# Down-projection matmuls between the last chunk pairs of the up-projection, in a streaming-encoder layer on eight cores

## The chip, the cores and the metric

The kernel runs on eight cores of one Trainium2 chip. Each core computes one of the eight sequences of the batch, with the same program and without talking to the others. The metric is the device time of the slowest core, in microseconds.

## The reference

One encoder layer, for each sequence of 16 meta tokens and 4096 tokens of width 1024. A token mixer joins a pooling branch and an eight-head latent attention that is causal by chunks of 64 tokens; a gated feed-forward part with a short causal convolution follows. What the change touches is that second part and the attention that runs beside it:

```
def conv_ffn(h, w_up, conv_w, conv_b, w_down):
    L = h.shape[1]
    a = h @ w_up                                   # 1024 -> 2 x 2816
    ap = jnp.pad(a, ((0, 0), (CONV_W - 1, 0), (0, 0)))
    c = ap[:, 0:L] * conv_w[0]
    for k in range(1, CONV_W):                     # width 3, per channel
        c = c + ap[:, k:k + L] * conv_w[k]
    c = c + conv_b
    gate, up = jnp.split(c, 2, axis=-1)
    return (jax.nn.silu(gate) * up) @ w_down       # 2816 -> 1024
...
        sc = jnp.where(mask[None, None], sc, neg)
        p = jax.nn.softmax(sc, axis=-1).astype(v.dtype)
        outs.append(jnp.einsum('bhqk,bkhd->bqhd', p, v[:, :ke]))
...
        h = layer_norm(ALPHA * h + t, ln1_g[i], ln1_b[i])
        f = conv_ffn(h, w_ffn_up[i], ffn_conv_w[i], ffn_conv_b[i], w_ffn_down[i])
        h = layer_norm(ALPHA * h + f, ln2_g[i], ln2_b[i])
```

## The kernel before

The sequence is cut into eight tiles of 512 tokens, numbered 0 to 7 here. Weights and activations of the matmuls are bf16, sums are f32. The program of each engine is written out by hand, and engines meet by semaphores; a table from an earlier build tells each wait its count.

For each tile i there is a *period* that does two things at once: the feed-forward part of tile i and the attention of tile i + 1. Ahead of it stand the input projections of tile i + 1, behind it the merge of tile i + 1 (gates, branch projections, output projection). The order within a period is a list of tokens that `stage_order` makes, and all engines walk through the same list:

- First the up-projection: 22 chunk pairs (jc = 0 to 21), each pair two branches (gate, up) of eight matmuls (L592) into one PSUM bank each. There are eight banks, taken in turn by `bank()`; a bank is free again when VectorE has done its last convolution step on it (key `cw0`). For each branch ScalarE does the third tap and the bias (L811), VectorE the other two taps (L1101, then L1104); then ScalarE's silu (L817) and VectorE's product (L1118) write chunk jc of the hidden activations to `sb_arena` (key `glu`). Behind pair 1 stands `front2`, the query, key and value projections of tile i + 1.
- Then the down-projection (L608), in two halves of the output: 22 chunks (kc) times four blocks of 128 tokens (s) per half, accumulated in four banks, 4 to 7. VectorE adds each finished block to the residual (L1136).
- From token 356 (`first`) on, attention is spread among the down matmuls in proportion (`weight`, three times as dense at the turn of the halves): score (L501) into banks 2 and 3 in turn, exp by ScalarE (L766), value (L521) into banks 0 and 1, and per head the reciprocal and product (L1029, L1032). Tile i + 1 has 8 x (5 + 4(i + 1)) scores: 72 in the period of tile 0, 264 in that of tile 6. The third score needs the bank of the first, and a value needs its exp.
- Marks put other work of VectorE at token numbers: pooling sums (`window`), and the norm of the input of tile i + 2 (`xstat`, `xnorm`, `xcast`).
- At the token ("down", 0, 0, 3) ScalarE does the last silu and VectorE the last product and four normalization steps of the residual, `residual_l1` (L895).

In tile 0 the same up-projection also treats the 16 meta tokens: one more bank (key `hold`, L585) and 16 small matmuls ahead of each pair. The last tile has no attention beside it, and does the second half of its down-projection block by block. Weights come by SyncE's queue into six slots, in the order in which TensorE uses them.

Of the kernel before, what the change touches and what calls it, by code (L numbers as in the profile page):

```python
# [18 lines left out]
NFC = 22  # L19
# [113 lines left out]
def stage_order(i, NT):  # L133


    dense = [("up", jc, br, kc) for jc in range(NFC) for br in range(2) for kc in range(8)]
    dense += [("down", 0, kc, s) for kc in range(NFC) for s in range(4)]
    if i < NT - 1:
        dense += [("down", 1, kc, s) for kc in range(NFC) for s in range(4)]
    else:  # L140
        dense += [("down", 1, kc, s) for s in range(4) for kc in range(NFC)]
    more = i + 1 < NT
    attn = list(attn_order(i + 1)) if more else []
    first, last = 356, len(dense) - 8
    weight = [(3.0 if 440 <= n < 444 else 1.0) if first <= n < last else 0.0 for n in range(len(dense))]
    total = sum(weight)
    marks = {}
    if more:
        marks[2 * 16] = [("front2",)]
        for g in range(4):  # L150
            marks[360 + 28 * g] = [("window", g)]
    if i + 2 < NT:
        for s in range(4):
            marks.setdefault(366 + 34 * s, []).append(("xstat", s))
            marks.setdefault(374 + 34 * s, []).append(("xnorm", s))
            marks.setdefault(396 + 34 * s, []).append(("xcast", s))
    out, credit, a = [], 0.0, 0
    for n, tok in enumerate(dense):
        out += marks.get(n, [])
        out.append(tok)  # L160
        credit += weight[n] * len(attn) / total
        while a < len(attn) and (credit >= a + 1 or n == last):
            out.append(attn[a])
            a += 1
    return out
# [27 lines left out]
def build_once(NT, table, strict):  # L193
# [17 lines left out]
    with st:  # L211
# [88 lines left out]
        S = Signals(nc, st, table[0] if table else {}, strict)  # L300
# [24 lines left out]
        def tensor_program(pe):  # L325
# [246 lines left out]
            def period(i):  # L572
                down_bank, wd = {}, {}
                banks.start(0, 8, 2 if i == 0 and NT > 1 else 0)
                for tok in ORDER[i]:
                    if tok == ("down", 0, 0, 0):
                        banks.span(4, 8)
# [21 lines left out]
                    elif tok[0] == "down":  # L599
                        half, kc, s = tok[1:]  # L600
                        if kc == 0:
                            down_bank[s] = bank(("res2", i, s, half))
# [4 lines left out]
                        b = down_bank[s]  # L607
# [52 lines left out]
        def scalar_program(act):  # L660
# [159 lines left out]
            def period(i):  # L820
                for tok in ORDER[i]:
# [5 lines left out]
                    elif tok == ("down", 0, 0, 3):  # L827
# [44 lines left out]
        def vector_program(dve):  # L872
# [248 lines left out]
            def period(i):  # L1121
                for tok in ORDER[i]:
# [5 lines left out]
                    elif tok[0] == "down" and tok[2] == 0 and tok[3] == 3 and tok[1] == 0:  # L1128
# [352 lines left out]
```

## Time and profile before

| | us |
|---|---|
| median of 3 runs | 2948.18 |
| lowest, highest | 2829.94, 3008.71 |
| profiled execution | 2829.65 |
| its span, slowest core | 2828.1 |
| TensorE busy | 2349.6 (83%) |
| VectorE busy | 1786.7 (63%) |
| ScalarE busy | 1476.8 (52%) |
| spans of the eight cores | 2807.4 to 2828.1 |

The span goes from the first to the last instruction of the slowest core, and the profile is of that core. PE is TensorE, DVE VectorE, ACT ScalarE. A matmul of 512 columns is shown with the time from its start to the end of its results (0.38 us at full clock), and the next starts before that end; the distance of starts tells the pace. The granted clock (PEclk) is a share of 2.4 GHz, and 0.5 is the lower level, 1.2 GHz.

### The profile page before, as it was taken

The numbers are of one execution on the slowest core, as the hardware profiler recorded it, in microseconds if no ns is written. First come the engines' busy times: TensorE is split into PE (matmuls) and PEld (weight loads), VectorE is DVE, ScalarE is ACT, GpSimd is POOL, SyncE is SP. The second block draws the span as 40 slices with busy tenths as digits, with TensorE's granted clock in tenths as the row PEclk, the third lists the DMA queues.
The fourth block names the chain that finished last, engine by engine and source line by source line (L and its number), as shares of the span: only waits on it lengthen the run. The fifth ranks groups of instructions, "written<-read, shape, count | busy, mean of one in ns | idle before, by whom it ended". The sixth has DMA issues, their size and how long they took to land.

```text
span 2828.1 us, 42097 instructions; the slowest of 8 cores (2807.4 to 2828.1 us)
## 1 busy us (share of the span) xinstructions
PE 2349.6 (83%) x11008; PEld 993.5 (35%) x11008; DVE 1786.7 (63%) x2499; ACT 1476.8 (52%) x2914; POOL 255.2 (9%) x506
## 2 busy tenths in 40 slices
PE   0442389999989998999899998998989989799796
PEld 0210144434433443344333442334423344233342
DVE  2542257876886787577865686456854478422786
ACT  0241126543665366725585357844578545787151
POOL 1110102211000100010000000010000010000100
PEclk9855699999989998999899998999989999899998
DMA  9999744445534553554355553654534445232542
GB/s 151 160 129 156 121 153 149 129 147 196 173 116 134 201 167 100 170 187 152 104 151 154 171 168 95 154 176 129 174 94 134 147 164 170 77 98 84 179 147 85
DMA packets 127151, 406.04 MB, mean 144 GB/s; under 512 B 15456, under 2 KB 22880, under 8 KB 126064
## 3 DMA queue, kind: packets, MB, share of 16 engines
q1 hardware_dynamic: 100448, 291.55, 34.4%
q0 software_dynamic: 22848, 104.25, 16.8%
q10 hardware_dynamic: 3632, 7.56, 1.1%
q8 instruction: 105, 1.72, 0.3%
q14 instruction: 118, 0.97, 0.1%
HBM read 386.95 MB, written 75.76 MB: 164 GB/s over the span
## 4 chain that ended last, share of the span: by engine, by line
PE 49%; DVE 21%; issue 12%; ACT 7%; DMA 5%; another core or an unknown queue 4%; POOL 1%; DVEq 1%; ACTq 0%; POOLq 0%; SPq 0%
PE ps L351 18%; PE ps L501 8%; PE ps L608 8%; DVE sb_cc L1101 8%; PE ps L521 7%; DVE sb_cc L1104 5%; ACT sb_pt L766 5%; PE ps L565 4%; PE ps L592 3%; DVE sb_rec L1029 2%; DMA sb_wslot<-wtb 2%; DMA sb_consts<-consts 2%; PE ps L363 1%; DVE sb_cn L945 1%
## 5 line engine op out<-in xcount | busy, mean ns | idle before, releaser
L766 ACT ACTIVATE sb_pt<-ps 128x512 bf16<-128x512 f32 (+3 forms) x1216 | 677.1, 562 | 129.3 <-PE ps L501 82.7
L592 PE MATMUL ps<-sb_hTh,sb_wslot 128*128 128x512 bf16 x2816 | 615.1, 379 | 1.6 <-DVE sb_hTh L1093 1.2
L608 PE MATMUL ps<-sb_wslot,sb_arena 128*128 128x512 bf16 x1408 | 504.9, 391 | 36.9 <-DVE sb_cc L1104 32.0
L1029 DVE RECIPROCAL sb_rec<-ps 64x512 f32<-64x512 f32 x64 | 215.0, 3359 | 388.1 <-PE ps L521 387.1
L351 PE MATMUL ps<-sb_hTx,sb_wslot 128*128 128x512 bf16 (+1 forms) x1664 | 409.9, 397 | 23.6 <-ACT sb_hTx L676 20.2
L592 PEld LDWEIGHTS ps<-sb_hTh,sb_wslot 128*128 128x128 bf16 x2816 | 273.9, 98 | 334.0 <-issue 11.7
L501 PE MATMUL ps<-sb_qa,sb_kslot 96*128 96x512 bf16 x896 | 350.7, 392 | 37.6 <-ACT sb_pt L766 23.9
L521 PE MATMUL ps<-sb_pt,sb_kslot 128*128 128x512 bf16 x896 | 345.9, 386 | 0.0
L811 ACT ACTIVATE sb_cc<-ps,sb_consts 128x512 f32<-128x512 f32 x352 | 272.4, 774 | 137.6 <-DVE sb_arena L1118 100.2
L1104 DVE SCALAR_TENSOR_TENSOR sb_cc<-ps,sb_consts,sb_cc 128x510 f32<-128x510 f32 x352 | 263.3, 748 | 38.0 <-DVE sb_cc L1101 1.8
L1101 DVE SCALAR_TENSOR_TENSOR sb_cc<-ps,sb_consts,sb_cc 128x511 f32<-128x511 f32 x352 | 262.7, 746 | 31.7 <-ACT sb_cc L811 31.3
L351 PEld LDWEIGHTS ps<-sb_hTx,sb_wslot 128*128 128x128 bf16 (+1 forms) x1664 | 164.7, 101 | 234.2 <-issue 65.4
L788 ACT ACTIVATE sb_cc<-ps,sb_consts 128x512 f32<-128x512 f32 x128 | 88.0, 688 | 253.2 <-PE ps L351 238.5
L817 ACT ACTIVATE sb_cc<-sb_cc 128x512 f32<-128x512 f32 x176 | 110.9, 630 | 183.2 <-DVE sb_cc L1110 183.1
L608 PEld LDWEIGHTS ps<-sb_wslot,sb_arena 128*128 128x128 bf16 x1408 | 138.0, 99 | 156.9 <-issue 75.0
L501 PEld LDWEIGHTS ps<-sb_qa,sb_kslot 96*128 96x128 bf16 x896 | 87.4, 98 | 270.0 <-issue 251.5
L1217 POOL TENSOR_SCALAR sb_stat<-sb_stat 128x1 f32<-128x1 f32 (+1 forms) x98 | 52.4, 535 | 1205.4 <-DVE sb_stat L879 1203.6
L1043 DVE SCALAR_TENSOR_TENSOR sb_cc<-sb_cc,ps 128x512 f32<-128x512 f32 x128 | 84.7, 683 | 82.7 <-PE ps L351 80.0
L1118 DVE TENSOR_TENSOR sb_arena<-sb_cc 128x512 bf16<-128x512 f32 x176 | 120.0, 682 | 11.6 <-ACT sb_cc L817 11.6
L521 PEld LDWEIGHTS ps<-sb_pt,sb_kslot 128*128 128x128 bf16 x896 | 88.3, 99 | 78.6 <-issue 10.8
L565 PE MATMUL ps<-sb_wslot,sb_arena 128*128 128x512 bf16 x512 | 113.1, 379 | 1.6 <-DVE sb_arena L1050 1.6
L895 DVE SCALAR_TENSOR_TENSOR sb_htm<-sb_htm,sb_stat,sb_lnbc 128x1024 f32<-128x1024 f32 x68 | 85.3, 1281 | 21.3 <-POOL sb_stat L1220 17.1
(154 smaller groups left out, 2259.1 us busy)
## 6 DMA issues: line engine op xcount, KB each, us to landing
sb_wslot<-wtb SPq DMA_DIRECT2D x432, 512.0 KB, 4.0
wtb<-wts POOLq DMA_DIRECT2D x54, 512.0 KB, 50.6
sb_kslot<-kvv SPq DMA_DIRECT2D x96, 256.0 KB, 4.6
sb_kslot<-kvk SPq DMA_DIRECT2D x96, 192.0 KB, 3.8
out<-sb_htm POOLq DMA_DIRECT2D x32, 512.0 KB, 6.0
res<-sb_xr POOLq DMA_DIRECT2D x28, 512.0 KB, 4.8
sb_htm<-res POOLq DMA_DIRECT2D x28, 512.0 KB, 7.4
sb_xr<-x POOLq DMA_DIRECT2D x26, 512.0 KB, 7.0
```

The lines of the kernel that those rows point to most:

```text
L351: ins = pe.matmul(ps[b][0:lhsT(i).shape[1], 0:Tt], lhsT=lhsT(i), rhs=rhs(i), start=i == 0, stop=i == n - 1)
L501: pe.matmul(ps[b][0:M, n0:Tt], lhsT=K, rhs=qa[0:96, h * T + n0:h * T + Tt], start=True, stop=True).then_inc(*S.up("pe_scored", ("s", j, k)))
L521: pe.matmul(ps[o][:, n0:Tt], lhsT=V, rhs=pt[k % NP][0:M, n0:Tt], start=first, stop=last).then_inc(*S.up("pe_valued", ("pv", j, k)))
L565: ins = pe.matmul(ps[b][0:R, :], lhsT=mg, rhs=wo[kc // 4][:, (kc % 4) * 512:(kc % 4 + 1) * 512], start=kc == 0, stop=kc == 7)
L592: ins = pe.matmul(ps[b][:, :], lhsT=wu[:, kc * 256 + br * 128:kc * 256 + (br + 1) * 128], rhs=hTh[:, kc * T:(kc + 1) * T], start=kc == 0, ...
L608: ins = pe.matmul(ps[b][:, :], lhsT=arena[:, kc * T + s * 128:kc * T + (s + 1) * 128], rhs=wd[kc // 4][:, (kc % 4) * 512:(kc % 4 + 1) * 51 ...
L766: act.activation(out=p[0:M, n0:Tt], in_=ps[2 + k % 2][0:M, n0:Tt], func=AF.Exp, scale=ATTN_SCALE).then_inc(*S.up("act_exped", sig))
L811: act.activation(out=c[:, 0:T], in_=p[:, :], func=AF.Identity, bias=cst(C_CB + ch), scale=cst(C_CW + 88 + ch)).then_inc(*S.up("act_conv", ...
L1029: dve.reciprocal(out=rec[0:64, 0:Tt], in_=o[64:128, 0:Tt]).then_inc(*S.up("dve_attn", ("rec", j, h)))
L1101: dve.scalar_tensor_tensor(out=c[:, 1:T], in0=p[:, 0:T - 1], scalar=cst(C_CW + 44 + ch), in1=c[:, 1:T], op0=ALU.mult, op1=ALU.add).then_in ...
L1104: dve.scalar_tensor_tensor(out=c[:, 2:T], in0=p[:, 0:T - 2], scalar=cst(C_CW + ch), in1=c[:, 2:T], op0=ALU.mult, op1=ALU.add).then_inc(*S. ...
L1118: dve.tensor_tensor(out=arena[:, jc * T:(jc + 1) * T], in0=cv[d][:, 0:T], in1=cv[4 + d][:, 0:T], op=ALU.mult).then_inc(*S.up("dve_glu", (" ...
```

## The change

`stage_order` puts a part of the first half's down-projection into the up-projection. In tiles 0 to 6 two chunks (eight matmuls) stand behind each of pairs 18, 19, 20 and 21; in the last tile one chunk (four matmuls) stands behind each pair from 4 on. What is left of the half follows after pair 21. `spot` is the token number at which that rest begins and `turn` that of the second half; attention now begins four tokens behind `spot`, and the marks are counted from it. The last silu, the last product and `residual_l1` stand at a token of their own, ("last",), two tokens behind `spot`. The accumulators are now bank 4 + s by number (`swap`, which waits for whoever emptied the bank last), and from the first down matmul on up pairs take turns in banks 0 to 3. The number of instructions of each kind stays.

```diff
-    dense = [("up", jc, br, kc) for jc in range(NFC) for br in range(2) for kc in range(8)]
-    dense += [("down", 0, kc, s) for kc in range(NFC) for s in range(4)]
+    head = {jc: 1 for jc in range(4, NFC)} if i == NT - 1 else {18: 2, 19: 2, 20: 2, 21: 2}
+    dense, k = [], 0
+    for jc in range(NFC):
+        dense += [("up", jc, br, kc) for br in range(2) for kc in range(8)]
+        n = head.get(jc, 0)
+        dense += [("down", 0, kc, s) for kc in range(k, k + n) for s in range(4)]
+        k += n
+    spot = len(dense)
+    dense += [("down", 0, kc, s) for kc in range(k, NFC) for s in range(4)]
+    turn = len(dense)
...
-    first, last = 356, len(dense) - 8
-    weight = [(3.0 if 440 <= n < 444 else 1.0) if first <= n < last else 0.0 for n in range(len(dense))]
+    first, last = spot + 4, len(dense) - 8
+    weight = [(3.0 if turn <= n < turn + 4 else 1.0) if first <= n < last else 0.0 for n in range(len(dense))]
...
-            marks[360 + 28 * g] = [("window", g)]
+            marks[spot + 6 + 28 * g] = [("window", g)]
...
-            marks.setdefault(366 + 34 * s, []).append(("xstat", s))
-            marks.setdefault(374 + 34 * s, []).append(("xnorm", s))
-            marks.setdefault(396 + 34 * s, []).append(("xcast", s))
+            marks.setdefault(spot + 10 + 30 * s, []).append(("xstat", s))
+            marks.setdefault(spot + 18 + 30 * s, []).append(("xnorm", s))
+            marks.setdefault(spot + 36 + 30 * s, []).append(("xcast", s))
+    marks.setdefault(spot + 2, []).insert(0, ("last",))
...
                     if tok == ("down", 0, 0, 0):
-                        banks.span(4, 8)
+                        banks.span(0, 4)
...
                         if kc == 0:
-                            down_bank[s] = bank(("res2", i, s, half))
+                            for key in banks.swap(4 + s, ("res2", i, s, half)):
+                                pe.wait_ge(*S.at(key))
...
-                        b = down_bank[s]
+                        b = 4 + s
...
-                    elif tok == ("down", 0, 0, 3):
+                    elif tok == ("last",):
                         silu(i, NFC - 1)
...
-                    elif tok[0] == "down" and tok[2] == 0 and tok[3] == 3 and tok[1] == 0:
+                    elif tok[0] == "last":
                         product(i, NFC - 1)
                         residual_l1(i)
```

TensorE before, in the period of tile 3: the last pair (21) fills banks ps2 and ps3 and the first down matmuls follow, then attention. L592 is an up matmul, L608 a down matmul, L501 a score, and the names in brackets are the semaphores waited for.

```order
L592 MATMUL ps3<-sb_hTh,sb_wslot3 128x512 x7
L608 MATMUL ps4<-sb_wslot4,sb_arena 128x512 [waits s_dve_conv,s_weights_in4,s_dve_glu]
L608 MATMUL ps5<-sb_wslot4,sb_arena 128x512 [waits s_dve_conv]
L608 MATMUL ps6<-sb_wslot4,sb_arena 128x512 [waits s_dve_conv]
L608 MATMUL ps7<-sb_wslot4,sb_arena 128x512 [waits s_dve_conv]
L608 MATMUL ps4<-sb_wslot4,sb_arena 128x512 [waits s_dve_glu]
L501 MATMUL ps2<-sb_qa,sb_kmeta 16x512 [waits s_dve_rope,s_act_query,s_act_key,s_dve_ones,s_dve_conv]
L608 MATMUL ps5<-sb_wslot4,sb_arena 128x512
L501 MATMUL ps3<-sb_qa,sb_kslot2 128x512 [waits s_past_keys_in2,s_dve_conv]
L501 MATMUL ps2<-sb_qa,sb_kslot2 128x512 [waits s_act_exped]
```

TensorE now, same tile, from the two branches of pair 18 (ps4, ps5) to the start of pair 19 (L601 is the up matmul now, L618 the down matmul).

```order
L601 MATMUL ps4<-sb_hTh,sb_wslot4 128x512 x7
L601 MATMUL ps5<-sb_hTh,sb_wslot4 128x512 [waits s_dve_conv]
L601 MATMUL ps5<-sb_hTh,sb_wslot4 128x512 x7
L618 MATMUL ps4<-sb_wslot0,sb_arena 128x512 [waits s_dve_conv,s_weights_in0,s_dve_glu]
L618 MATMUL ps5<-sb_wslot0,sb_arena 128x512 [waits s_dve_conv]
L618 MATMUL ps6<-sb_wslot0,sb_arena 128x512 [waits s_dve_conv]
L618 MATMUL ps7<-sb_wslot0,sb_arena 128x512 [waits s_dve_conv]
L618 MATMUL ps4<-sb_wslot0,sb_arena 128x512 [waits s_dve_glu]
L618 MATMUL ps5<-sb_wslot0,sb_arena 128x512
L618 MATMUL ps6<-sb_wslot0,sb_arena 128x512
L618 MATMUL ps7<-sb_wslot0,sb_arena 128x512
L601 MATMUL ps0<-sb_hTh,sb_wslot5 128x512 [waits s_weights_in5,s_dve_conv]
```

The four first down matmuls, which wait for the convolution, moved from behind pair 21 to behind pair 18, and the first two of them go to the banks that pair 18 itself fills; pairs 19 to 21 stand behind them.

TensorE now, in the last tile, around the end of the up-projection: the second branch of pair 21, the five chunks of the first half that follow it (the rows that repeat are left out), and the first matmul of the second half, into ps4.

```order
L601 MATMUL ps3<-sb_hTh,sb_wslot3 128x512 x7
L618 MATMUL ps4<-sb_wslot5,sb_arena 128x512 [waits s_dve_glu]
...
L618 MATMUL ps4<-sb_wslot2,sb_arena 128x512 [waits s_dve_glu]
L618 MATMUL ps5<-sb_wslot2,sb_arena 128x512
L618 MATMUL ps6<-sb_wslot2,sb_arena 128x512
L618 MATMUL ps7<-sb_wslot2,sb_arena 128x512
L618 MATMUL ps4<-sb_wslot4,sb_arena 128x512 [waits s_dve_residual,s_weights_in4]
```

Before, all 22 chunks of the half stood there; now 17 of them stand ahead, between the pairs.

## Rows read from the trace of the kernel before

**Rows 1.** The page, its first line.

```profile
span 2828.1 us, 42097 instructions; the slowest of 8 cores (2807.4 to 2828.1 us)
```

**Rows 2.** Timeline, PE, tile 2: start, length, instruction, idle before.

```profile
1035.75 42.25 PE L592 MATMUL ps<-sb_hTh,sb_wslot 128*128 128x512 bf16 x195
...
1077.91 0.38 PE L608 MATMUL ps<-sb_wslot,sb_arena 128*128 128x512 bf16 x1
...
1079.81 0.38 PE L608 MATMUL ps<-sb_wslot,sb_arena 128*128 128x512 bf16 x1 [1.52 <-DVE sb_cc L1104]
...
1089.68 0.59 PE L501 MATMUL ps<-sb_qa,sb_kmeta 96*16 96x512 bf16 x1 [4.86 <-DVE sb_cc L1104]
...
1094.75 0.58 PE L501 MATMUL ps<-sb_qa,sb_kslot 96*128 96x512 bf16 x1 [2.37 <-ACT sb_pt L766]
...
1098.76 0.63 PE L521 MATMUL ps<-sb_pt,sb_kslot 128*128 128x512 bf16 x1
1099.18 0.63 PE L501 MATMUL ps<-sb_qa,sb_kslot 96*128 96x512 bf16 x1
...
1101.28 0.38 PE L521 MATMUL ps<-sb_pt,sb_kslot 128*128 128x512 bf16 x1
```

**Rows 3.** Timeline, DVE, tile 2: last convolution steps of pairs 18 and 21.

```profile
1078.92 0.75 DVE L1104 SCALAR_TENSOR_TENSOR sb_cc<-ps,sb_consts,sb_cc 128x510 f32<-128x510 f32 x1
...
1090.90 0.75 DVE L1104 SCALAR_TENSOR_TENSOR sb_cc<-ps,sb_consts,sb_cc 128x510 f32<-128x510 f32 x1
```

**Rows 4.** Windows view: stretch, length, busy (instructions) by engine, PEclk, DMA.

```profile
1078.00:1101.00 23.00, 10.23 (x24) 2.68 (x23) 20.33 (x32) 11.90 (x22) 1.36 (x4) 0.56 0.04 12
```

**Rows 5.** Timeline, ACT, exps of tile 2, then of tile 6.

```profile
1094.02 1.06 ACT L766 ACTIVATE sb_pt<-ps 16x512 bf16<-16x512 f32 x2
...
1098.69 0.60 ACT L766 ACTIVATE sb_pt<-ps 128x512 bf16<-128x512 f32 x1 [0.68 <-PE ps L501]
...
1102.25 1.25 ACT L766 ACTIVATE sb_pt<-ps 128x512 bf16<-128x512 f32 x2 [0.40 <-PE ps L501]
...
2503.30 7.01 ACT L766 ACTIVATE sb_pt<-ps 128x512 bf16<-128x512 f32 x11 [0.22 <-PE ps L501]
```

**Rows 6.** Windows view, attention stretches of tiles 0 to 4 and 6.

```profile
535.00:607.00 72.00, 67.93 (x297) 28.01 (x298) 63.69 (x64) 44.63 (x103) 9.58 (x16) 0.91 0.52 156
808.00:893.00 85.00, 82.06 (x366) 33.82 (x366) 64.02 (x65) 63.76 (x136) 9.69 (x16) 0.96 0.49 145
1094.00:1196.00 102.00, 98.94 (x431) 38.70 (x431) 63.38 (x64) 82.40 (x168) 9.45 (x15) 0.96 0.50 144
1398.00:1516.00 118.00, 113.81 (x494) 44.65 (x494) 63.90 (x64) 101.19 (x199) 9.56 (x16) 0.97 0.49 138
1718.00:1857.00 139.00, 133.02 (x560) 49.46 (x560) 64.19 (x65) 120.56 (x232) 10.74 (x16) 0.97 0.50 132
...
2421.00:2602.00 181.00, 171.37 (x689) 61.61 (x689) 46.22 (x41) 158.33 (x297) 0.45 (x1) 0.97 0.35 92
```

**Rows 7.** Timeline, last tile: two rows of PE, two of DVE.

```profile
2685.91 71.06 PE L592 MATMUL ps<-sb_hTh,sb_wslot 128*128 128x512 bf16 x328 [1.16 <-DVE sb_hTh L1093]
...
2790.34 9.87 PE L608 MATMUL ps<-sb_wslot,sb_arena 128*128 128x512 bf16 x45 [0.41 <-DVE sb_htm L1136]
...
2688.89 0.75 DVE L1101 SCALAR_TENSOR_TENSOR sb_cc<-ps,sb_consts,sb_cc 128x511 f32<-128x511 f32 x1 [3.33 <-ACT sb_cc L811]
...
2704.06 0.75 DVE L1104 SCALAR_TENSOR_TENSOR sb_cc<-ps,sb_consts,sb_cc 128x510 f32<-128x510 f32 x1
```

**Rows 8.** Timeline, tile 0: three rows of PE, one of DVE.

```profile
519.66 3.61 PE L592 MATMUL ps<-sb_hTh,sb_wslot 128*128 128x512 bf16 x16
...
523.52 3.61 PE L592 MATMUL ps<-sb_hTh,sb_wslot 128*128 128x512 bf16 x16
...
531.15 0.56 PE L501 MATMUL ps<-sb_qa,sb_kmeta 96*16 96x512 bf16 x1 [2.72 <-DVE sb_cc L1104]
...
532.37 0.75 DVE L1104 SCALAR_TENSOR_TENSOR sb_cc<-ps,sb_consts,sb_cc 128x510 f32<-128x510 f32 x1
```

More of the change, by code:

```diff
@@ L572, in period @@
             def period(i):
-                down_bank, wd = {}, {}
+                wd = {}
                 banks.start(0, 8, 2 if i == 0 and NT > 1 else 0)
```

## The prediction

> **What bounds the kernel now.** I read the page first [rows 1]: 2828.1 us from the first to the last instruction, 2829.65 us for the execution that was profiled. The median of the three runs shown is 2948.18 us and the lowest 2829.94 us, so the profile stands at the lowest of them and 118 us under the median. The sum is made against 2829.65 and forecasts a run like the profiled one.
>
> Then the timeline of the place that the diff touches, the end of the up-projection in tile 2. TensorE runs the up matmuls without a break: 195 in 42.25 us [rows 2], 0.217 us each, so a chunk pair of 16 takes 3.47 us. VectorE's last convolution step of pair 18 starts at 1078.92 and that of pair 21 at 1090.90 [rows 3], so a pair takes it 3.99 us, and it has no gap. So TensorE gets ahead by half a microsecond a pair and eight banks let it. When its last up matmul is done (1077.9), VectorE is only finishing pair 18 of 0 to 21; it ends the last convolution at 1090.90 + 0.75 = 1091.65, almost 14 us later. TensorE pays for its lead now: waits of 1.5 us for the banks of pairs 18 and 19 and 4.86 us ahead of the first score, and then matmuls at 0.43 us instead of 0.217 until 1101.28 [rows 2]. Over 1078 to 1101 the granted clock is 0.56 [rows 4], mostly the lower of its two levels, 1.2 of 2.4 GHz.
>
> What waits behind this is ScalarE: its first exp is at 1094.02, and by 1102.25 it has done seven tiles of probabilities, 1.28 us apart where TensorE is at half clock [rows 5]. Undisturbed it does one in 7.01/11 = 0.64 us.
>
> Last, the attention stretch of each tile 0 to 6, from the first exp on, in one table, of whose seven rows that of tile 5 is left out [rows 6]. A single exp is busy for 0.60 of its 0.64 us [rows 5], so each ScalarE instruction carries some 0.04 us besides. ScalarE's floor is its busy time plus 0.04 per instruction; TensorE's is its count by 0.217:
>
> tile 0: 72 us long; ScalarE 49, TensorE 64. Tile 1: 85; 69, 79. Tile 2: 102; 89, 93. Tile 3: 118; 109, 107. Tile 4: 139; 130, 121. Tile 5: 159; 150, 135. Tile 6: 181; 170, 149.
>
> So TensorE sets the pace of tiles 0 and 1, tile 2 and 3 are mixed, and ScalarE sets that of tiles 4 to 6. This decides what moved down matmuls are worth: 30 of them cost 6.5 us of TensorE in the stretch, and nothing where ScalarE is the longer one.
>
> **The change, tiles 1 to 6.** It adds and removes no instruction. It puts eight down matmuls behind each of pairs 18 to 21 and fixes their accumulators to banks 4 to 7. The order shows that banks 4 and 5 are those that pair 18 itself has just filled. Before, TensorE met these two after pair 21, now right after pair 18, three pairs earlier.
>
> 1. The wait. Pair 18 ends at 1077.9 - 48 x 0.217 = 1067.5. VectorE frees bank 5 at 1078.92 + 0.75 = 1079.7, and the matmul that waits for it stands at 1079.81 today [rows 2, 3]; nothing ahead of it on VectorE changes, so it stands there again. TensorE thus idles for 12.1 us but for one matmul. Queued behind that wait is the up-projection of pairs 19 to 21, and VectorE and ScalarE wait for that.
>
> 2. The refill. From 1079.81 to the end of pair 21's second branch are 7 + 16 + 8 + 16 + 8 + 16 = 71 matmuls, 15.4 us at 0.217. After the idle time the clock is low; in the rows matmuls stand densely from 1094.75 on, 0.43 apart, and are back at 0.217 by 1101.28, some 6 us [rows 2], so I charge 14 matmuls at 0.43, 3.0 us more. No other wait is on the way: banks 0 to 3 are free in time. Pair 21 ends at 1098.2.
>
> 3. The conversion. In the last tile the first pair shows what lies between the end of a branch's eight matmuls (2685.91 + 8 x 0.217 = 2687.64) and VectorE's start on it (2688.89): 1.3 us [rows 7]. VectorE's two steps take 0.85 and 0.75. The last convolution is done at 1098.2 + 1.3 + 1.6 = 1101.1, where it was 1091.65: **9.4 us later**, and the first exp with it, at 1103.4.
>
> 4. What comes back. By then TensorE's clock is up, so the 0.64 us per exp lost today over the first seven (1102.25 - 1094.02 - 7 x 0.64 = 3.7 us) is not lost. But the third score needs the first exp, so TensorE idles for some 2 us between its last down matmul and that exp; I charge 1.2 us for this (between nothing and the whole 3.7) and book 2.5 us back.
>
> 5. Thirty fewer down matmuls in the stretch: 6.5 us where TensorE sets the pace. Over the larger floor, and less the 3.7 us, the stretches of tiles 2 to 6 still have 5 to 7 us on top, whatever the density of down matmuls. I leave this 5 us where it is. Tile 2 then falls from 98 to ScalarE's 89 + 5: 4 us back. Tile 3 gives 0.5, tiles 4 to 6 nothing, and tile 1, where TensorE's floor falls to 73 and ScalarE's is 69, 5 of the 6.5. VectorE is busy 64 us of 85 or more there, so its late start is covered.
>
> Tile 1: 9.4 - 2.5 - 5 = +1.9. Tile 2: +2.9. Tile 3: +6.4. Tiles 4 to 6: +6.9 each, 20.7. Together +31.9.
>
> **Tile 0** has three banks a pair (the meta tokens' product takes one), and a pair lasts 3.86 us (519.66 to 523.52) [rows 8], near VectorE's 3.99. Its four accumulators fall on banks last used by pairs 16 and 17, so the wait behind pair 18 is some 1.2 us. VectorE's last convolution, 532.37 + 0.75 = 533.1 today [rows 8], then ends at about 536, 2.8 us late. In return the 2.72 us wait ahead of the first score and the slow clock behind it [rows 8] go, and 6.5 us of matmuls leave a stretch where TensorE is the pace. That would be 7 us; but VectorE is busy for 63.7 of its 72 us [rows 6], so I take 4 us: **-4**.
>
> **The last tile** has one chunk of four down matmuls behind each pair from 4 on. The first four wait about 1 us for bank 7 (VectorE ends pair 3 at 2704.06 + 0.75 [rows 7], TensorE is there at 2703.9). From then on a pair with its four takes 4.34 us, above VectorE's 3.99, so TensorE is the pace: 17 of them end at 2778.9. Pair 21 is convolved at 2780.9, its silu and product end at 2782.8, then come four residual steps (4.9 us, hidden under the down-projection today, bare here) and the first half's residual, 0.7. The second half, which waits for it, starts at 2788.5 where it is 2790.34 [rows 7]. The 1.8 us go to the low clock after waits of 1.4 and 4.7 us: **0**, between -3 and +2.
>
> **Sum:** 31.9 - 4 + 0 = +28, 2857.5; **I predict 2858 us**, 1.0% slower.
>
> **The rivals.** *First, more comes back (about 2840).* If the density of down matmuls hampers ScalarE's score and exp chain also in tiles 3 to 6, 3 us of their 5 us excess go too, 12 us in all: 2846, and with no refill loss (1.2 x 6) 2839. For it: the floors of tile 3 lie only 2 us apart. Against: the excess is as large in tile 6, with 0.6 down matmuls an item, as in tile 3 with one.
>
> *Second, faster (about 2810).* TensorE is the pace in all seven stretches. Then all 6.5 us return, and with the 3.7 us, each of tiles 1 to 6 gains 0.8; tile 0 gives 7, the last 3: 2829.65 - 5 - 10 = 2815, and down to about 2800 if the clock does not fall while TensorE waits behind pair 18 (3 us in six tiles less). It decides once stretches 4 to 6 shorten by over 9.4 us. Against it stand ScalarE's floors of 130, 150 and 170 us.
>
> *Third, slower by over 2% (about 2930).* The half clock holds through the refill: 71 matmuls at 0.43 in place of 14, 12 us more in each of six tiles, +72. For it: today the low clock lasts for some 20 us at this place. Against it: in all of that TensorE hardly had a dense run, and it rose some 6 us after one began [rows 2]; the refill is dense.
> The Trainium skill, "TensorE: Matmul & The Clock Gate", section "Seeing it yourself", says that the clock gate has been seen stuck at a reduced rate for over 50 us. By that the refill would never see full clock; the rows show none that lasts so long beside dense matmuls.
>
> **How the numbers follow.** Main case 0.62, first rival 0.20, second 0.11, third 0.07. The main case's terms run from +15 (VectorE's delay half absorbed) to +57 (nothing comes back in any tile, 6 x 9.4), so 2840 to 2886; with the first rival below, the range is 2828 to 2886. A measurement tells about 2% from no change, which is 2773 and 2886: faster by more needs more than even the second rival gives, 0.01; slower by more is the third rival and a little of the main case's upper edge, 0.09; within, 0.90.
>
> **What would show it.** In the changed profile's timeline of tiles 1 to 6: a wait of over 10 us on the first two down matmuls behind pair 18, ended by VectorE's second convolution step; about 14 matmuls at 0.43 behind it; VectorE idle for some 7 us between pairs 18 and 19; the first exp 9 us later than now after the tile's first up matmul; exps 0.64 apart at once; the stretch of tile 6 about 2.5 us shorter, that of tile 1 7 us. Wrong would be: no such wait, since the banks rotate otherwise; or stretches 4 to 6 that shorten by 6 us and more, since then TensorE's load and not ScalarE held them.

## The result, and the profile after

| | before | changed |
|---|---|---|
| median, us | 2841.52 | 2873.36 |
| lowest, us | 2829.94 | 2864.62 |
| profiled execution, us | 2829.65 | 2873.36 |
| its span, us | 2828.1 | 2871.8 |

Five runs of each. The changed kernel is slower: ratio 1.0122, with a 95% interval of 1.0088 to 1.0155. That is within 2%, and clear of no change. In some executions the cores of a die run at a lower mean clock (the times of 2948.18 and 3008.71 us, two of the first three of before, were such, which is why the median shown ahead of the prediction was 2948.18), and every ratio in this text leaves them out. The ratio stands for some 35 us; the two profiled executions are 43.7 us apart, since the profile of before stands at the lowest of its kernel's times and that of the changed kernel at its median.

The page of the changed kernel, first the span, as in [rows 1], then three groups (down matmuls, ScalarE's tap of the convolution, VectorE's first step):

```profile
span 2871.8 us, 42097 instructions; the slowest of 8 cores (2840.2 to 2871.8 us)
...
L618 PE MATMUL ps<-sb_wslot,sb_arena 128*128 128x512 bf16 x1408 | 478.7, 393 | 83.7 <-DVE sb_cc L1114 71.6
...
L821 ACT ACTIVATE sb_cc<-ps,sb_consts 128x512 f32<-128x512 f32 x352 | 272.7, 775 | 141.3 <-DVE sb_arena L1128 71.6
...
L1111 DVE SCALAR_TENSOR_TENSOR sb_cc<-ps,sb_consts,sb_cc 128x511 f32<-128x511 f32 x352 | 262.7, 746 | 92.0 <-ACT sb_cc L821 91.7
```

The same three groups on the page of the kernel before:

```profile
L608 PE MATMUL ps<-sb_wslot,sb_arena 128*128 128x512 bf16 x1408 | 504.9, 391 | 36.9 <-DVE sb_cc L1104 32.0
...
L811 ACT ACTIVATE sb_cc<-ps,sb_consts 128x512 f32<-128x512 f32 x352 | 272.4, 774 | 137.6 <-DVE sb_arena L1118 100.2
...
L1101 DVE SCALAR_TENSOR_TENSOR sb_cc<-ps,sb_consts,sb_cc 128x511 f32<-128x511 f32 x352 | 262.7, 746 | 31.7 <-ACT sb_cc L811 31.3
```

The down matmuls (L618) now wait 71.6 us for VectorE's last convolution step (L1114) instead of 32.0. VectorE's first step (L1111), which had 31.7 us of idle time ahead of it, now has 92.0, nearly all of it for ScalarE's tap. ScalarE in turn waits less for VectorE (71.6 us instead of 100.2), and the rest of its idle time, which is nearly all for TensorE's up matmuls, went from 37 to 70 us. Each waits for the other in turn.

Where it happens is the end of the up-projection. The timeline of PE in tile 2 of the changed kernel, which answers to [rows 2]:

```profile
1090.04 0.58 PE L618 MATMUL ps<-sb_wslot,sb_arena 128*128 128x512 bf16 x1 [10.42 <-DVE sb_cc L1114]
1091.79 3.15 PE L618 MATMUL ps<-sb_wslot,sb_arena 128*128 128x512 bf16 x7 [1.17 <-DVE sb_cc L1114]
1094.73 4.20 PE L601 MATMUL ps<-sb_hTh,sb_wslot 128*128 128x512 bf16 x16
1098.77 1.89 PE L618 MATMUL ps<-sb_wslot,sb_arena 128*128 128x512 bf16 x8
...
1105.68 3.62 PE L601 MATMUL ps<-sb_hTh,sb_wslot 128*128 128x512 bf16 x16
1109.13 2.97 PE L618 MATMUL ps<-sb_wslot,sb_arena 128*128 128x512 bf16 x13
1112.03 0.38 PE L510 MATMUL ps<-sb_qa,sb_kmeta 96*16 96x512 bf16 x1
...
1115.45 0.38 PE L510 MATMUL ps<-sb_qa,sb_kslot 96*128 96x512 bf16 x1 [2.50 <-ACT sb_pt L776]
```

Behind pair 18 TensorE waits 10.42 us for the first and 1.17 us for the second of the banks that it has just filled. Then seven down matmuls take 1094.73 - 1091.79 = 2.94 us, 0.42 apiece, and the first 16 up matmuls 4.04 us instead of 3.47: the granted clock is 0.51 from 1092 to 1096, some way into pair 19, and 1.00 from 1096 to 1114. The timeline of DVE beside it, which answers to [rows 3]:

```profile
1091.82 0.17 DVE L1120 TENSOR_TENSOR sb_cc<-sb_cc,sb_hadd 128x4 f32<-128x4 f32 x1 [0.17 <-DVE sb_cc L1114]
1098.27 0.75 DVE L1111 SCALAR_TENSOR_TENSOR sb_cc<-ps,sb_consts,sb_cc 128x511 f32<-128x511 f32 x1 [6.29 <-ACT sb_cc L821]
...
1103.46 0.75 DVE L1111 SCALAR_TENSOR_TENSOR sb_cc<-ps,sb_consts,sb_cc 128x511 f32<-128x511 f32 x1 [1.13 <-ACT sb_cc L821]
...
1108.63 0.75 DVE L1111 SCALAR_TENSOR_TENSOR sb_cc<-ps,sb_consts,sb_cc 128x511 f32<-128x511 f32 x1 [1.13 <-ACT sb_cc L821]
```

VectorE had no gap between these pairs before; now it has one of 6.29 us ahead of pair 19 and 1.13 us ahead of pairs 20 and 21, since a pair with its eight down matmuls takes TensorE 5.2 us against VectorE's 4.0. The three gaps are 8.55 us, and the first exp of this tile comes 8.7 us later. And ScalarE, which answers to [rows 5]:

```profile
1114.72 1.80 ACT L776 ACTIVATE sb_pt<-ps 16x512 bf16<-16x512 f32 x3
1117.00 0.60 ACT L776 ACTIVATE sb_pt<-ps 128x512 bf16<-128x512 f32 x1 [0.48 <-PE ps L510]
1118.28 0.60 ACT L776 ACTIVATE sb_pt<-ps 128x512 bf16<-128x512 f32 x1 [0.68 <-PE ps L510]
1119.56 0.60 ACT L776 ACTIVATE sb_pt<-ps 128x512 bf16<-128x512 f32 x1 [0.68 <-PE ps L510]
...
1121.51 1.09 ACT L776 ACTIVATE sb_pt<-ps 128x512 bf16<-128x512 f32 x2 [0.45 <-PE ps L530]
```

The first exp stands at 1114.72, 116.4 us after the tile's first up matmul; before it was 107.7. The exps are not at full pace at once: two of them still stand 1.28 us apart, behind scores at half clock, and the first seven take 1121.51 - 1114.72 = 6.79 us where they took 8.23 before.

The attention stretches from the first exp on, tiles 0 to 4 and 6, in the windows view, as in [rows 6]:

```profile
542.00:610.00 68.00, 59.56 (x269) 25.07 (x269) 62.16 (x63) 45.30 (x103) 10.03 (x16) 0.92 0.56 147
824.00:902.00 78.00, 75.59 (x333) 29.83 (x333) 63.83 (x64) 63.00 (x135) 9.59 (x16) 0.98 0.60 144
1114.00:1211.00 97.00, 91.86 (x399) 35.09 (x399) 64.20 (x65) 82.88 (x168) 9.80 (x16) 0.98 0.63 140
1428.00:1545.00 117.00, 110.07 (x463) 40.55 (x463) 64.59 (x65) 101.42 (x200) 11.12 (x16) 0.99 0.49 131
1756.00:1891.00 135.00, 128.06 (x526) 46.06 (x526) 63.88 (x64) 119.35 (x230) 10.53 (x15) 0.99 0.46 128
...
2469.00:2645.00 176.00, 166.74 (x655) 58.25 (x655) 45.98 (x41) 157.69 (x296) 0.38 (x1) 0.99 0.35 89
1089.00:1112.00 23.00, 20.79 (x85) 8.79 (x85) 13.20 (x22) 7.19 (x16) 0.00 (x0) 0.85 0.25 77
```

They are all shorter and hold 28 to 34 fewer matmuls, and the granted clock in them, which was 0.91 to 0.97, is 0.92 to 0.99. The last row is the end of the up-projection of tile 2, from the wait to the first score: 0.85, where [rows 4] has 0.56.

For the whole span I cut each core's trace at the first up matmul, the first exp and the last exp of each tile (the up stretch runs from the first up matmul to the first exp, the attention stretch to the last exp, the merge stretch from there to the next tile's first up matmul) and took the median over the six cores of each profile whose records of up matmuls are complete. In us:

| stretch | tile 0 | 1 | 2 | 3 | 4 | 5 | 6 | sum |
|---|---|---|---|---|---|---|---|---|
| up, before | 107.5 | 106.8 | 107.7 | 108.0 | 107.3 | 108.4 | 107.7 | 753.4 |
| up, changed | +3.5 | +9.4 | +8.7 | +8.7 | +8.9 | +8.3 | +8.8 | +56.3 |
| up, forecast | +2.8 | +9.4 | +9.4 | +9.4 | +9.4 | +9.4 | +9.4 | +59.2 |
| attention, before | 72.0 | 84.4 | 101.9 | 117.9 | 138.4 | 158.3 | 180.0 | 853.0 |
| attention, changed | -4.0 | -6.4 | -5.4 | -1.8 | -3.0 | -1.7 | -4.4 | -26.9 |
| attention, forecast | -6.8 | -7.5 | -6.5 | -3.0 | -2.5 | -2.5 | -2.5 | -31.3 |

The last tile, from its first up matmul to the end, went from 142.2 to 143.0. The rest, 3 us ahead of the first up matmul and 6 over the seven merge stretches, is in code that the change does not touch. (Medians of parts do not add up exactly: the median span of these six cores went up by 41.4 us, the parts by 39.)

### The profile page after: what moved, and what is told of

The parts are those of the page before. It is cut to its first block, busy times and chain, and to the rows that moved or that the text cites. A ratio compares the mean times of both kernels' runs of the same rounds, so it can differ in the third digit from the quotient of the medians.

```text
span 2871.8 us, 42097 instructions; the slowest of 8 cores (2840.2 to 2871.8 us)
## 1 busy us (share of the span) xinstructions
PE 2368.4 (82%) x11008; PEld 995.3 (35%) x11008; DVE 1788.7 (62%) x2499; ACT 1476.8 (51%) x2914; POOL 255.2 (9%) x506
## 4 chain that ended last, share of the span: by engine, by line
PE 49%; DVE 19%; issue 12%; ACT 10%; DMA 4%; another core or an unknown queue 4%; POOL 1%; DVEq 1%; ACTq 1%; POOLq 0%; SPq 0%
PE ps L360 18%; ACT sb_pt L776 8%; PE ps L618 7%; DVE sb_cc L1111 7%; PE ps L510 7%; PE ps L530 6%; PE ps L601 5%; DVE sb_cc L1114 4%; PE ps L574 3%; DMA sb_wslot<-wtb 2%; DVE sb_rec L1039 2%; DMA sb_consts<-consts 2%; PE ps L372 1%; PE ps L452 1%
## 5 line engine op out<-in xcount | busy, mean ns | idle before, releaser
L601 PE MATMUL ps<-sb_hTh,sb_wslot 128*128 128x512 bf16 x2816 | 623.8, 381 | 1.2 <-DVE sb_hTh L1103 1.2
L618 PE MATMUL ps<-sb_wslot,sb_arena 128*128 128x512 bf16 x1408 | 478.7, 393 | 83.7 <-DVE sb_cc L1114 71.6
L601 PEld LDWEIGHTS ps<-sb_hTh,sb_wslot 128*128 128x128 bf16 x2816 | 275.7, 98 | 337.2 <-issue 17.4
L510 PE MATMUL ps<-sb_qa,sb_kslot 96*128 96x512 bf16 x896 | 344.3, 384 | 36.9 <-ACT sb_pt L776 31.5
L821 ACT ACTIVATE sb_cc<-ps,sb_consts 128x512 f32<-128x512 f32 x352 | 272.7, 775 | 141.3 <-DVE sb_arena L1128 71.6
L1111 DVE SCALAR_TENSOR_TENSOR sb_cc<-ps,sb_consts,sb_cc 128x511 f32<-128x511 f32 x352 | 262.7, 746 | 92.0 <-ACT sb_cc L821 91.7
L1114 DVE SCALAR_TENSOR_TENSOR sb_cc<-ps,sb_consts,sb_cc 128x510 f32<-128x510 f32 x352 | 263.3, 748 | 38.0 <-DVE sb_cc L1111 1.8
L618 PEld LDWEIGHTS ps<-sb_wslot,sb_arena 128*128 128x128 bf16 x1408 | 139.3, 99 | 203.8 <-issue 119.4
L1128 DVE TENSOR_TENSOR sb_arena<-sb_cc 128x512 bf16<-128x512 f32 x176 | 120.1, 682 | 11.6 <-ACT sb_cc L827 11.6
L814 ACT ACTIVATE sb_halo<-ps 128x2 f32<-128x2 f32 x308 | 50.6, 164 | 125.1 <-PE ps L601 124.9
L574 PE MATMUL ps<-sb_wslot,sb_arena 128*128 128x512 bf16 x512 | 113.1, 379 | 1.6 <-DVE sb_arena L1060 1.6
```

The source lines that it names most:

```text
L510: pe.matmul(ps[b][0:M, n0:Tt], lhsT=K, rhs=qa[0:96, h * T + n0:h * T + Tt], start=True, stop=True).then_inc(*S.up("pe_scored", ("s", j, k)))
L574: ins = pe.matmul(ps[b][0:R, :], lhsT=mg, rhs=wo[kc // 4][:, (kc % 4) * 512:(kc % 4 + 1) * 512], start=kc == 0, stop=kc == 7)
L601: ins = pe.matmul(ps[b][:, :], lhsT=wu[:, kc * 256 + br * 128:kc * 256 + (br + 1) * 128], rhs=hTh[:, kc * T:(kc + 1) * T], start=kc == 0, ...
L618: ins = pe.matmul(ps[b][:, :], lhsT=arena[:, kc * T + s * 128:kc * T + (s + 1) * 128], rhs=wd[kc // 4][:, (kc % 4) * 512:(kc % 4 + 1) * 51 ...
L821: act.activation(out=c[:, 0:T], in_=p[:, :], func=AF.Identity, bias=cst(C_CB + ch), scale=cst(C_CW + 88 + ch)).then_inc(*S.up("act_conv", ...
L1111: dve.scalar_tensor_tensor(out=c[:, 1:T], in0=p[:, 0:T - 1], scalar=cst(C_CW + 44 + ch), in1=c[:, 1:T], op0=ALU.mult, op1=ALU.add).then_in ...
```

## The experiments

The theory after this result: the cost is the wait of TensorE for the pair that it has just filled, which holds up pairs 19 to 21 and starves VectorE. The rival: it is the load, 24 more matmuls between pair 18 and the end of pair 21, wherever TensorE waits. Differences below are against the same profile of before.

**Only the last tile.**

```diff
-    head = {jc: 1 for jc in range(4, NFC)} if i == NT - 1 else {18: 2, 19: 2, 20: 2, 21: 2}
+    head = {jc: 1 for jc in range(4, NFC)} if i == NT - 1 else {}
```

> The change in the last tile alone; tiles 0 to 6 keep their down matmuls behind pair 21. Theory (the cost is the wait behind pair 18 in tiles 1 to 6, the last tile is about even): the last tile, from its first up matmul to the end, 143 us as in the changed kernel against 142 before, and the whole within 3 us of the kernel before. Rival (the last tile carries a real part of the loss): its stretch over 145 us, the whole 5 us or more slower.

The times are too few for a ratio; the lowest is 2842.43 us, that of before in the same set 2828.44. In the profile the last tile takes 143.3 us, as expected, and the up stretches of tiles 1 to 6 are within 0.8 us of before. But the expectation that the whole stays within 3 us was missed: tile 0's attention stretch is 7.0 us longer, and 6.4 us stand ahead of the first up matmul, where nothing differs. The 7.0 us are put down to the marks of VectorE's other work, which this kernel too has every 30 tokens instead of every 34: in tile 0 they are all that differs, but for the place of the last silu and product by a token or two; no run moves them alone in this kernel. The waits of PE in tile 0's attention:

```profile
PE ps L618 <- DVE sb_htm L1146: 10.7, 1, 10.7
```

TensorE waits 10.7 us at the turn of the halves for VectorE's residual step; in the profile of before it is 2.9 us and in the changed one 5.7:

```profile
PE ps L608 <- DVE sb_htm L1136: 2.9, 1, 2.9
```

```profile
PE ps L618 <- DVE sb_htm L1146: 5.7, 1, 5.7
```

**All but the last tile.**

```diff
-    head = {jc: 1 for jc in range(4, NFC)} if i == NT - 1 else {18: 2, 19: 2, 20: 2, 21: 2}
+    head = {} if i == NT - 1 else {18: 2, 19: 2, 20: 2, 21: 2}
```

> The change in tiles 0 to 6 alone; the last tile does its down-projection behind pair 21 as before. Theory: all of the loss is here, 30 to 37 us slower than the kernel before: up stretches of tiles 1 to 6 (first up matmul to first exp) at 116 us against 107 to 108, attention stretches 2 to 6 us shorter. Rival: under 25 us slower, then the last tile or something that spans tiles has the rest.

Ratio 1.0122 (1.0100 to 1.0145), some 35 us and the whole loss. Up stretches of tiles 1 to 6 at 116.1 to 116.8 us, attention as in the changed kernel. The last tile takes 143.2 us here, with its down matmuls in their old places, so its part is nothing that can be measured.

**The wait alone.** The kernel before, with one wait:

```diff
+                        if (jc, br, kc) == (19, 0, 0) and 0 < i < NT - 1:
+                            pe.wait_ge(*S.at(("cw0", i, 18, 1)))
```

> The kernel before, with one wait added ahead of pair 19 in tiles 1 to 6, until VectorE has convolved pair 18; no matmul moves. Theory: TensorE resumes 12 us late, refills with 48 matmuls, 14 of them at half clock (13.4 us), so the last convolution is 4 to 5 us late, less than in the changed kernel since 24 down matmuls do not stand between the pairs; the waits at the first down matmuls vanish and the attention gains the clock back, 2 to 3 us: 8 to 18 us slower in all. Rival (the wait is harmless since VectorE has work in hand): up stretches within 1 us of 107.5 and the whole the same as before.

Ratio 1.0102 (1.0082 to 1.0123), some 29 us, where 8 to 18 were expected. PE in tile 2:

```profile
1102.00 12.51 PE L594 MATMUL ps<-sb_hTh,sb_wslot 128*128 128x512 bf16 x48 [12.40 <-DVE sb_cc L1112]
...
1121.44 0.58 PE L501 MATMUL ps<-sb_qa,sb_kslot 96*128 96x512 bf16 x1 [2.58 <-ACT sb_pt L768]
...
1123.32 0.63 PE L501 MATMUL ps<-sb_qa,sb_kslot 96*128 96x512 bf16 x1
```

The wait is 12.40 us, and the 48 up matmuls behind it take 12.3 us, 1.9 more than at full clock. The up stretches are 4.3 to 5.6 us longer, as expected. What I had not expected is that the attention gains nothing (-0.6 to +0.1 us): TensorE falls back to the low clock at the first scores (0.43 us apart from 1123.32 on), which wait 2.58 us for the first exp. That nothing comes back accounts for most of the excess over 8 to 18 us. So more than half of the 9 us per tile is the wait, and the moved matmuls are not needed to make the kernel 1% slower.

**Half the load.** The changed kernel, one chunk behind each of the four pairs:

```diff
-    head = {jc: 1 for jc in range(4, NFC)} if i == NT - 1 else {18: 2, 19: 2, 20: 2, 21: 2}
+    head = {jc: 1 for jc in range(4, NFC)} if i == NT - 1 else {18: 1, 19: 1, 20: 1, 21: 1}
```

> The changed kernel with one chunk in place of two behind each of pairs 18 to 21, so the wait behind pair 18 stays and half of the moved matmuls go. Theory (of the 9 us per tile the 24 down matmuls between pair 18 and the end of pair 21 are 4.3 beside the wait alone, 0.22 each): 12 fewer give an up stretch of 113.9 us, 2.6 us less in each of tiles 1 to 6; the attention of tiles 1 and 2 is 3 us longer, that of the others the same within 1 us: 5 to 12 us faster than the changed kernel. Rival (only the wait counts): up stretches stay at 116 us.

Ratio 1.0133 (1.0104 to 1.0162). The up stretches are 113.6 to 114.2 us where 113.9 was expected: 12 matmuls fewer, 2.6 us less. But the whole is no faster than the changed kernel, where 5 to 12 us had been expected. The attention gives it back: tile 1's is 6.9 us longer than in the changed kernel, for 16 matmuls that cost 3.5, and those of tiles 0 and 2 are 4.0 and 3.3 us longer. PE's waits in that stretch, this kernel, then the changed one:

```profile
PE ps L618 <- DVE sb_htm L1146: 4.9, 2, 2.7
```

```profile
PE ps L510 <- ACT sb_pt L776: 2.9, 3, 2.3
PE ps L530 <- ACT sb_pt L780: 0.5, 2, 0.3
```

Here TensorE waits 4.9 us at the turn, and in the changed kernel not at all. Moving tokens moves the turn and the marks against VectorE's other work. That this is worth as much as the matmuls fits the numbers, but no run moves the one without the other. In tiles 4 to 6, where ScalarE is the pace, half the load gave back 2.3, 0.8 and 2.7 us of the 3.0, 1.7 and 4.4.

**TensorE busy in place of waiting.** The changed kernel, with matmuls whose result is overwritten:

```diff
+                        if (half, kc, s) == (0, 0, 0) and 0 < i < NT - 1:
+                            for key in banks.emptied.get(6, ()):
+                                pe.wait_ge(*S.at(key))
+                            for n in range(48):
+                                pe.matmul(ps[6][:, :], lhsT=hTh[:, 0:128], rhs=hTh[:, 0:T], start=True, stop=True)
```

> The changed kernel with 48 more matmuls (10.4 us at full clock) behind pair 18 in tiles 1 to 6, into a free bank whose content the first down matmul overwrites; TensorE works instead of waiting. Theory (3 of the 9 us per tile are the half clock after the wait): the up stretch falls from 116.5 to 113.5 us, 6 tiles, so 15 to 20 us faster than the changed kernel and 14 to 20 us slower than before. Rival (the clock term is nothing, all is waiting and load): up stretches stay at 116 us.

Ratio 1.0072 (1.0044 to 1.0101), some 20 us slower than before and 14 faster than the changed kernel. PE in tile 2, then VectorE's first step of pair 19:

```profile
1073.97 10.52 PE L614 MATMUL ps<-sb_hTh 128*128 128x512 bf16 x48
...
1086.32 1.67 PE L623 MATMUL ps<-sb_wslot,sb_arena 128*128 128x512 bf16 x7 [1.52 <-DVE sb_cc L1119]
1087.83 3.62 PE L601 MATMUL ps<-sb_hTh,sb_wslot 128*128 128x512 bf16 x16
1091.28 1.89 PE L623 MATMUL ps<-sb_wslot,sb_arena 128*128 128x512 bf16 x8
...
1090.78 0.75 DVE L1116 SCALAR_TENSOR_TENSOR sb_cc<-ps,sb_consts,sb_cc 128x511 f32<-128x511 f32 x1 [4.28 <-ACT sb_cc L826]
```

The refill now runs at full clock (seven down matmuls in 1.51 us, 16 up in 3.45), and VectorE's gap ahead of pair 19 is 4.28 us instead of 6.29. The up stretch is 1.5 to 2.6 us shorter than in the changed kernel, 2.1 in the mean of tiles 1 to 6: the clock's part is 2 us a tile, not 3. The attention stretches are 5.5 us longer in sum than in the changed kernel; why is open.

**The accumulators in the oldest banks.** One line, the start of the rotation (it also shifts tile 0, from 2 to 3, and the last tile, from 0 to 2):

```diff
-                banks.start(0, 8, 2 if i == 0 and NT > 1 else 0)
+                banks.start(0, 8, 2 if i == NT - 1 else (3 if i == 0 else 6))
```

> The changed kernel with only the start of the bank rotation shifted, so that the four down accumulators take the banks freed longest ago (those of pairs 15 and 16), and pairs 19 to 21 take those of 17 and 18 as they come free. Same matmuls in the same order. Theory (it is the wait for the pair just filled that starves VectorE): TensorE now waits in pieces ahead of pairs 19 to 21, VectorE has no gap, the up stretch of tiles 1 to 6 is back at 107 to 108 us, the attention stretches stay short as in the changed kernel or shorter: 25 to 35 us faster than the kernel before, ratio 0.988 to 0.992. Rival (the load of 32 more matmuls ahead of the last exp's start is what costs, whatever the bank): up stretches at 113 us or more, and the whole no faster than before.

Ratio 0.9918 (0.9882 to 0.9955): faster than both kernels (some 23 us faster than before, where 25 to 35 were expected), and 0.9918 / 1.0122 = 0.980 of the changed one. PE in tile 2:

```profile
1069.68 0.75 PE L618 MATMUL ps<-sb_wslot,sb_arena 128*128 128x512 bf16 x2
1071.94 0.38 PE L618 MATMUL ps<-sb_wslot,sb_arena 128*128 128x512 bf16 x1 [1.50 <-DVE sb_cc L1114]
1074.05 2.29 PE L618 MATMUL ps<-sb_wslot,sb_arena 128*128 128x512 bf16 x5 [1.74 <-DVE sb_cc L1114]
1076.14 5.33 PE L601 MATMUL ps<-sb_hTh,sb_wslot 128*128 128x512 bf16 x16
...
1088.22 3.62 PE L601 MATMUL ps<-sb_hTh,sb_wslot 128*128 128x512 bf16 x16
...
1097.99 0.38 PE L510 MATMUL ps<-sb_qa,sb_kslot 96*128 96x512 bf16 x1 [2.50 <-ACT sb_pt L776]
```

The same matmuls in the same order, and the waits behind pair 18 are 1.50 and 1.74 us in place of 10.42 and 1.17. The low clock is not gone with the long wait: the 16 matmuls of pair 19 take 5.2 us, and the granted clock from 1076 to 1082 is 0.70. Still TensorE is at pair 21 in time, and VectorE's only gap is ahead of that pair:

```profile
1090.05 0.16 DVE L1120 TENSOR_TENSOR sb_cc<-sb_cc,sb_hadd 128x4 f32<-128x4 f32 x1 [0.17 <-DVE sb_cc L1114]
1091.17 0.75 DVE L1111 SCALAR_TENSOR_TENSOR sb_cc<-ps,sb_consts,sb_cc 128x511 f32<-128x511 f32 x1 [0.96 <-ACT sb_cc L821]
```

Up stretches of tiles 1 to 6 are -1.3 to +1.9 us from before, attention stretches 1.8 to 7.9 us shorter. The load as such costs about 1 us a tile when the banks are right (behind the long wait it costs 3.4 to 4.1: the changed kernel's up stretches less those of the wait alone). This separates the two theories: which bank the accumulator takes was worth 8 us in the mean of six tiles (7.3 to 10.1).

**More of it, spread.** With those banks, one chunk behind each of pairs 10 to 21 in tiles 1 to 6, and the residual steps of the last tile behind pairs 9, 12, 15 and 18:

```diff
+    head = {18: 2, 19: 2, 20: 2, 21: 2} if i == 0 else {jc: 1 for jc in range(10, NFC)}
+    if i == NT - 1:
+        head = {jc: 1 for jc in range(4, NFC)}
...
+                        if i == NT - 1 and br == 1 and jc in (9, 12, 15, 18):
+                            q = jc // 3 - 3
+                            spread(i, "l1", q, htm[q], 2, htm[q], "dve_normed", ("nrm", "l1", i, q))
```

> The oldest-bank rotation, and in tiles 1 to 6 one chunk behind each of pairs 10 to 21 in place of two behind the last four (12 chunks in place of 8), and in the last tile the four residual normalization steps behind pairs 9, 12, 15 and 18. Theory (TensorE has some 10 us in hand before pair 21 that VectorE does not miss): up stretches 107 to 109 us, attention of tiles 1 and 2 another 2 to 3 us shorter than with the oldest banks, the last tile 3 to 5 us shorter: 8 to 14 us faster than with the oldest banks alone, ratio to before 0.987 to 0.990. Rival (VectorE is starved again by the load): up stretches 111 us or more and no gain over the oldest banks.

Ratio 0.9977 (0.9961 to 0.9993), where 0.987 to 0.990 was expected: worse than eight chunks. The up stretches were right (107.3 to 108.1 us), so TensorE does have that much in hand, but the attention stretches grew instead of shrinking: 80.2 us in tile 1 where the oldest banks have 76.5, 101.2 against 94.6 in tile 2, though each holds 16 down matmuls fewer than there; and the merge stretches are 9 us longer in sum. Nor did the last tile gain more than 0.2 us on the 140.9 of the oldest banks: VectorE ends its last convolution 97.8 us behind the tile's first up matmul instead of 93.8, and so gives back 4.0 of the 4.9 us that the residual steps take. A stretch that has lost its down matmuls has also lost the room for the marks between them, and in tile 2 TensorE now waits 2.7 us at the turn for VectorE's residual step, where with the oldest banks it does not; whether this is the cause was not tested.

**The turn of tile 0.** With the oldest banks, in tile 0 alone (`xcast` too now stands 16 tokens behind its `xstat` there, and not 26):

```diff
-            marks[spot + 6 + 28 * g] = [("window", g)]
+            marks[(390, 448, 474, 500)[g] if i == 0 else spot + 6 + 28 * g] = [("window", g)]
...
+            x0 = (394, 446, 470, 494)[s] if i == 0 else spot + 10 + 30 * s
```

> The oldest-bank rotation, and in tile 0 alone the second pooling sum and the second input norm of VectorE stand behind the turn of the down-projection's halves instead of ahead of it (some 6 us of VectorE work). Theory (tile 0's attention got back only 4 of the 6.8 us forecast since TensorE waits 5.7 us at the turn for VectorE's residual steps, which come late behind this work): that wait shrinks to under 2 us and the attention stretch of tile 0 from 67.6 to 63 to 65 us; the whole 2 to 4 us faster than with the oldest banks alone. Rival (VectorE's total of 62 us is the bound, wherever its work stands): the wait moves elsewhere and the stretch stays at 67 us or more.

Ratio 0.9926 (0.9904 to 0.9949), not to be told from the oldest banks alone; 2 to 4 us less had been expected. The wait at the turn is gone, and others stand in its place, in PE's waits of tile 0 and what follows:

```profile
PE ps L361 <- DVE sb_htm L1147: 8.6, 1, 8.6
PE ps L531 <- DVE sb_oT L1043: 6.0, 1, 6.0
```

The stretch is 68.6 us (67.6 with the oldest banks), and the merge behind it 5 us longer. That is what the rival says: the wait moves elsewhere, as it would where VectorE's total is the bound. No run lessens that total, so the bound itself is argued.

**The kernel before once more.**

> The kernel before, unchanged, profiled once more. If the 9 us that the changed kernel's profile shows beside the attention and up stretches (3 us up to the first up matmul, 6 us over the seven merge stretches) are spread between executions, this profile has them too: 427 to 431 us up to the first up matmul, and a span of 2835 to 2845 us. If they come from the change, it reads 424 to 425 us and a span near 2828 us.

One execution, 2833.0 us, span 2831.5. Up and attention stretches repeat within 0.4 us, but for tile 1's up stretch (+1.3); 424.8 us stand ahead of the first up matmul. That alone would say that the changed kernel's 427.7 comes from the change. But all eleven profiles have the same work up to that point, and it takes from 420.7 us (turn of tile 0) to 430.9 (last tile alone), so this part varies by itself; in the first profile of before alone its cores differ from 418.6 to 429.3 us. So do the merge stretches: single ones of the unchanged kernel moved by -2.5 to +1.7 us in this repeat, with a sum of -1.8, and its last tile took 143.4 us, so the 143.0 of the changed kernel is no difference. The merge stretches of tile 5, before and changed, are the ones furthest apart:

```profile
2222.00:2314.00 92.00, 85.56 (x424) 39.69 (x424) 64.53 (x88) 26.75 (x42) 13.18 (x24) 0.98 0.53 178
```

```profile
2258.00:2353.00 95.00, 88.59 (x424) 40.37 (x424) 64.62 (x88) 26.54 (x40) 12.47 (x24) 0.95 0.53 173
```

The same 424 matmuls, one wait of 3.0 or 3.2 us for VectorE and one of 2.9 for ScalarE in either; the granted clock is 0.98 in one and 0.95 in the other, and the stretch 3.3 us longer. In the repeat of before this stretch is 1.7 us longer. Whether the change shifts these clock episodes or they fall by chance stays open.

## Why the prediction was right, and where it was wrong

- **The step that failed most is the base of the sum**: "The sum is made against 2829.65 and forecasts a run like the profiled one". That execution stood at the lowest run, under a median of 2948.18, and nothing in the sum says how far above such a run the result would lie. The median of before is now 2841.52, 12 us above my base, so that 2858 is 0.6% above the kernel before, half of the 1.22% measured, and read against the 2948.18 shown it was even a gain of 3%. As a ratio to its own base the forecast was 1.0100, inside the measured interval; as a time it was 15 us low: 11.9 from the base and 3.5 from the rest. In the profiles the stretches that had a term give +56.3 - 26.9 = +29.4 where 59.2 - 31.3 = +27.9 was forecast: two errors of 3 and 4 us that nearly cancel, so that the closeness of the sum is in part luck. The 9 us in untouched stretches had no term; the unchanged kernel, too, moves by several us there.
- **The wait (step 1)** came as forecast: "TensorE thus idles for 12.1 us but for one matmul"; the trace has 10.42 + 1.17 = 11.6. The oldest banks, which take the long wait away and leave the matmuls where they are, and the wait alone, which does the reverse, both show it as the main cause.
- **The refill and the conversion (steps 2 and 3)**: 9.4 us a tile forecast, 8.3 to 9.4 measured, 8.8 in the mean of tiles 1 to 6. The part that was too large is the clock: 3.0 us for 14 matmuls, where the trace has 2.0 (from 1091.79 to 1098.77, 23 matmuls in 6.98 us instead of 4.99) and the busy wait gives back 2.1.
- **What comes back (steps 4 and 5)** was mis-sized: 31.3 us forecast, 26.9 measured. Step 4 says "By then TensorE's clock is up", books 2.5 us back in each of tiles 1 to 6, and has as its sign exps "0.64 apart at once". The sign did not come. The clock was up, but TensorE's 2.50 us wait for the first exp was followed by half clock again (granted clock 0.72 from 1116 to 1122), and the first seven exps of tile 2 gave back 8.23 - 6.79 = 1.4 us. On tile 0 the failed sentence is "That would be 7 us; but VectorE is busy for 63.7 of its 72 us, so I take 4 us". Tile 0 came out at 3.5 - 4.0 = -0.5. The likely cause was named and not carried through: VectorE starts 3.5 us late and is busy for 62 of the 68 us, and when its work was moved in "The turn of tile 0" the wait only went elsewhere. Tiles 1 to 3 gave back 13.6 us of 17.0, and tiles 4 to 6 9.1 where 7.5 was booked.
- **The density of down matmuls** counts a little where ScalarE is the pace, against "tiles 4 to 6 nothing": with the same wait behind pair 18, half the load gave 2.3, 0.8 and 2.7 us there and the whole load 3.0, 1.7 and 4.4. That is the first rival in part.
- **The last tile**: waits of 1.4 and 4.7 us forecast, 1.57 and 4.73 in the trace, and +0.8 us where 0 between -3 and +2 was forecast, no more than the last tile of the unchanged kernel differs between two profiles (142.2 and 143.4):

```profile
2747.86 0.38 PE L618 MATMUL ps<-sb_wslot,sb_arena 128*128 128x512 bf16 x1 [0.97 <-DVE sb_cc L1114]
...
2825.79 1.02 PE L618 MATMUL ps<-sb_wslot,sb_arena 128*128 128x512 bf16 x4 [1.57 <-DVE sb_arena L1128]
2831.55 21.69 PE L618 MATMUL ps<-sb_wslot,sb_arena 128*128 128x512 bf16 x88 [4.73 <-DVE sb_htm L1146]
```

- **The second and third rival** fell. Stretches 4 to 6 shortened by 1.7 to 4.4 us, not by 9.4; and the clock rose within pair 19. The Trainium skill, "TensorE: Matmul & The Clock Gate", section "Seeing it yourself", tells of a clock gate stuck at a reduced rate for over 50 us; in the eleven profiles here no run of dense matmuls stood at 0.43 us apart for longer than 6.4 us.

## What to carry to other kernels

When work is moved ahead in a rotation of PSUM banks, look up which bank each accumulator gets and who emptied it last: an accumulator that opens on the bank just filled waits for the slowest consumer, and everything queued behind it waits too. An engine's lead over its consumer is worth using, but only by work that needs nothing from that consumer. And set a forecast as a ratio to its base, and say how far above that base the kernel's median lies, when the profile shown is its fastest execution.

## What the runs showed of the hardware

- Behind the waits of 10.42 and 1.17 us TensorE ran at half clock for some 5 us of work (granted clock 0.51 from 1090 to 1096): 2.0 us lost per tile, and 48 matmuls in place of the long wait took that away. But waits of 1.50 and 1.74 us, one matmul apart, were also followed by half clock (0.70 from 1076 to 1082 with the oldest banks), so taking the long wait away did not give the clock back.
- A wait of 2.50 us for the first exp was followed by half clock in one profile and not in another: behind the score at 1115.45 in the changed kernel seven matmuls of tile 2 take 0.43 us each, from 1116.64 on, and behind the score at 1097.99 with the oldest banks they stay at 0.22.
- The kernel before, the same program, had medians of 2841.5, 2840.6, 2837.7 and 2826.1 us in four sets of runs, the last three of them on different chips: half a per cent, as much as some of the effects studied here.
